# Three u units of a channel mixer in split form, and both u units ahead of both v units

### What is the reference?

```
D_MODEL, SEQ, D_FF, FFN_CONV_K = 1024, 512, 2816, 3

def reference(x, ...):
    ...                                   # token mixers, merged into mix
    x = x + mix @ w_o[l]
    h2 = rmsnorm(x, norm_ffn_g[l])
    u, v = jnp.split(h2 @ w_up[l], 2, axis=-1)
    u = causal_dwconv(u, ffn_conv_w[l])
    x = x + (jax.nn.silu(u) * v) @ w_down[l]
    return rmsnorm(x, norm_final_g)
```

### What does the change do?

`U_SPLIT` names three of the eleven u units, the first of chunks 3 and 4 and the only one of chunk 5: they are no longer whole, so they get `hi` and `lo` halves like the other units, and TensorE multiplies them in three rounded matmuls per weight tile instead of a float32 one. For that, `h2_own` now holds the rounded h2 of all 68 rows and the low half of the core's own 64, and GpSimd makes a new tile `h2_lo`, the low half of all 68 rows. In chunks 1 to 4 the order of the units is u, u, v, v where it was u, v, u, v; the transposes of u follow the chunk's last v unit, those of v follow the last u unit of the next chunk, and the convolution, silu and gating move with them.

```diff
--- before.py
+++ after.py
@@ -72,6 +72,7 @@
 
 WARM_UPS, WARM_UPS_ON_X = 27, 6
 DOWN_LAG = 2
+U_SPLIT = ((3, 0), (4, 0), (5, 0))
 AHEAD = 8
 X_PARTS = ((0, 1), (1, 2), (2, 4), (4, 6), (6, KT))
 WIN_AT = 8
@@ -87,7 +88,8 @@
     units += [("wo", n, k) for k in range(2) for n in range(2)]
     down = [[("dn", j, 2) for j in range(4 * c, 4 * c + 4, 2)] for c in range(len(UP_W) - 1)] + [[("dn", FT - 2, 1), ("dn", FT - 1, 1)]]
     for c, w in enumerate(UP_W):
-        units += [("up", side, c, h) for h in range(2 * w // CH) for side in "uv"]
+        halves = range(2 * w // CH)
+        units += [("up", side, c, h) for h in halves for side in "uv"] if c == 0 else [("up", side, c, h) for side in "uv" for h in halves]
         if c >= DOWN_LAG:
             units += down[c - DOWN_LAG]
 
@@ -130,7 +132,7 @@
 
 def is_whole(n):
 
-    return UNITS[n][0:2] in (("up", "u"), ("br", 2))
+    return UNITS[n][0:2] in (("up", "u"), ("br", 2)) and not (UNITS[n][0] == "up" and UNITS[n][2:4] in U_SPLIT)
 
 
 SPLITS = [sum(not is_whole(m) for m in range(n + 1)) for n in range(NU)]
@@ -200,12 +202,14 @@
             put(first, u + 1, ("turn", "u%d" % c), ("taps", c), ("conv", c))
             put(first, u + 2, ("turn", "v%d" % c), ("silu", c), ("gated", c), ("gated_hi", c), ("gated_lo", c))
             continue
-        put(first, u + 2, ("turn", "u%d" % c), ("taps", c))
-        put(before, u + 2, ("conv", c))
-        put(first, u + 3, ("turn", "v%d" % c))
-        put(before, u + 3, ("silu", c))
-        put(first, u + 4, ("gated", c), ("gated_hi", c))
-        put(before, u + 4, ("gated_lo", c))
+        at = max(u + 2, v)
+        put(first, at, ("turn", "u%d" % c), ("taps", c))
+        put(before, at, ("conv", c))
+        put(before, at + 1, ("silu", c))
+        at = UNIT_NO["up", "u", c + 1, 2 * UP_W[c + 1] // CH - 1]
+        put(first, at, ("turn", "v%d" % c))
+        put(first, at + 1, ("gated", c), ("gated_hi", c))
+        put(before, at + 1, ("gated_lo", c))
 
     steps = [("hi", 0), ("lo", 0), ("norm", 0, 2), ("sq", 0, 2), ("hi", 1), ("lo", 1), ("norm", 2, 4), ("add", 1, 2), ("sq", 2, 4),
              ("hi", 2), ("lo", 2), ("norm", 4, 6), ("add", 2, 4), ("sq", 4, 6), ("hi", 3), ("lo", 3), ("norm", 6, KT), ("add", 4, 6),
@@ -386,7 +390,8 @@
         with ExitStack() as s:
             h2_f = sb("h2_f", [P, KT, ROWS], F, s)
 
-            h2_own = sb("h2_own", [P, KT, 2 * OWN], R, s)
+            h2_own = sb("h2_own", [P, KT, ROWS + OWN], R, s)
+            h2_lo = sb("h2_lo", [P, KT, ROWS], R, s)
 
             with ExitStack() as s_uv:
                 u_tok = sb("u_tok", [ROWS, 2, CH], F, s_uv)
@@ -554,7 +559,7 @@
         tanh_done = sem("tanh_done")
         mix_done, mix_hi_done, mix_lo_done = sem("mix_done"), sem("mix_hi_done"), sem("mix_lo_done")
         x2_done, x2_sq, x2_root = sem("x2_done"), sem("x2_sq"), sem("x2_root")
-        h2_f_done = sem("h2_f_done")
+        h2_f_done, h2_lo_done = sem("h2_f_done"), sem("h2_lo_done")
         cmp_out_done = sem("cmp_out_done")
         h2_own_hi, h2_own_done, own2_done, ident2_done = sem("h2_own_hi"), sem("h2_own_done"), sem("own2_done"), sem("ident2_done")
         g_fin_loaded = sem("g_fin_loaded")
@@ -737,8 +742,10 @@
                         pool.wait_ge(c_pv, 1)
                         pool.tensor_tensor(ident2, ident[:, 0:OWN], ident[:, OWN:P], ALU.add).then_inc(ident2_done, 1)
                     pool.wait_ge(h2_own_hi, m + 1)
-                    pool.tensor_tensor(h2_own[:, ms, OWN:2 * OWN], h2_f[:, ms, HALO:ROWS], h2_own[:, ms, 0:OWN].bitcast(F), ALU.subtract) \
+                    pool.tensor_tensor(h2_own[:, ms, ROWS:], h2_f[:, ms, HALO:ROWS], h2_own[:, ms, HALO:ROWS].bitcast(F), ALU.subtract) \
                         .then_inc(h2_own_done, 1)
+                    if m == 1:
+                        pool.tensor_tensor(h2_lo[:, :, :], h2_f[:, :, :], h2_own[:, :, 0:ROWS].bitcast(F), ALU.subtract).then_inc(h2_lo_done, 1)
 
         @block.tensor
         def _(pe):
@@ -904,7 +911,7 @@
                     op.then_inc(unit_done, 1)
                 elif u[0] == "up":
                     wide = UP_W[u[2]]
-                    if u[1] == "u":
+                    if is_whole(n):
                         whole = raw_of(n)[:, 0:width(n)].rearrange("p (k m) -> p k m", m=wide)
                     else:
                         hi, lo = parts(wide)
@@ -916,13 +923,17 @@
 
                         pe.wait_ge(uv_done, 2 * (u[2] - 2) + "uv".index(u[1]) + 1)
                     each = UNIT // wide
-                    pe.wait_ge(h2_f_done if u[1] == "u" else h2_own_done, 2 if u[3] or wide < CH else 1)
+                    if u[1] == "u" and not is_whole(n):
+                        pe.wait_ge(h2_lo_done, 1)
+                    pe.wait_ge(h2_f_done if is_whole(n) else h2_own_done, 2 if u[3] or wide < CH else 1)
                     for k in range(each):
                         kk = each * u[3] + k
                         if u[1] == "v":
 
-                            op = wide_last(kk, (b[:, 0:wide], h2_own[:, kk, :], hi[:, k, :]),
-                                           (b[0:OWN, 0:wide], h2_own[:, kk, 0:OWN], lo[:, k, :]))
+                            op = wide_last(kk, (b[:, 0:wide], h2_own[:, kk, HALO:], hi[:, k, :]),
+                                           (b[0:OWN, 0:wide], h2_own[:, kk, HALO:ROWS], lo[:, k, :]))
+                        elif not is_whole(n):
+                            op = acc3(b[0:ROWS, 0:wide], h2_own[:, kk, 0:ROWS], h2_lo[:, kk, :], hi[:, k, :], lo[:, k, :], kk == 0, kk == KT - 1)
                         else:
                             op = pe.matmul(b[0:ROWS, 0:wide], h2_f[:, kk, :], whole[:, k, :], start=kk == 0, stop=kk == KT - 1)
                     op.then_inc(unit_done, 1)
@@ -1310,7 +1321,7 @@
                     elif w[0] == "h":
                         m = int(w[1])
                         act.wait_ge(h2_f_done, m + 1)
-                        copy(h2_own[:, 4 * m:4 * m + 4, 0:OWN], h2_f[:, 4 * m:4 * m + 4, HALO:ROWS]).then_inc(h2_own_hi, 1)
+                        copy(h2_own[:, 4 * m:4 * m + 4, 0:ROWS], h2_f[:, 4 * m:4 * m + 4, :]).then_inc(h2_own_hi, 1)
                 elif kind == "taps":
 
                     c = step[1]
```

### Where does the old version spend its time?

The page is one execution under the profiler, slowest core; times in us unless marked ns, Lnnn a source line. Parts: engine busy times, 40 slices in busy tenths (PEclk is TensorE's granted clock), DMA queues, the critical chain, the costliest instruction groups (busy, mean ns, idle before and its releaser), DMA issues.

```text
span 333.3 us, 4452 instructions; the slowest of 8 cores (331.4 to 333.3 us)
## 1 busy us (share of the span) xinstructions
PE 318.6 (96%) x1637; PEld 216.4 (65%) x1637; DVE 244.8 (73%) x348; ACT 205.4 (62%) x261; POOL 18.6 (6%) x22
## 2 busy tenths in 40 slices
PE   8999999999999999987999999999999999999991
PEld 8888876887887676654667666545545535555760
DVE  0597589668663985888788887979579848485973
ACT  2585659665443468663767776435378666566664
POOL 1005000000000000000620000000220000000000
PEclk9999999999999999997999999999999999999998
DMA  7999999043031999969996788917999999999401
GB/s 143 299 313 305 341 322 344 30 126 106 20 128 61 317 322 322 302 211 313 319 326 205 219 252 285 310 59 247 315 316 346 356 339 339 338 345 355 142 0 31
DMA packets 13168, 81.41 MB, mean 244 GB/s; under 512 B 1564, under 2 KB 2012, under 8 KB 4315
## 3 DMA queue, kind: packets, MB, share of 16 engines
q1 hardware_dynamic: 13147, 81.13, 75.3%
HBM read 80.86 MB, written 0.26 MB: 243 GB/s over the span
## 4 chain that ended last, share of the span: by engine, by line
PE 83%; DVE 10%; issue 3%; ACT 3%; DVEq 0%; POOL 0%; ACTq 0%; POOLq 0%
PE acc L747 11%; PE acc L748 10%; PE acc L749 10%; PE acc L927 6%; PE out L927 4%; PE out L785 3%; PE out L1090 3%; PE turn L967 3%; PE score L946 2%; PE score L943 2%; PE acc L756 2%; DVE lo_h L1368 2%; PE acc L757 1%; DVE w_lo L1368 1%; PE out L747 1%
## 5 line engine op out<-in xcount | busy, mean ns | idle before, releaser
L1368 DVE TENSOR_TENSOR w_lo<-raw,w_hi 128x2048 fp32r<-128x2048 f32 (+1 forms) x31 | 65.8, 2127 | 19.4 <-ACT w_hi L1131 18.5
L1131 ACT ACTIVATE w_hi<-raw 128x2048 fp32r<-128x2048 f32 (+1 forms) x31 | 54.7, 1771 | 24.7 <-PE acc L749 12.2
L1259 ACT ACTIVATE p_f<-p_f,top 68x512 f32<-68x512 f32 x24 | 17.4, 724 | 18.6 <-DVE top L1534 18.1
L747 PE MATMUL acc<-w_hi,hw_hi 128*68 128x512 f32 x68 | 27.7, 408 | 0.0
L748 PE MATMUL acc<-w_hi,hw_lo 128*68 128x512 f32 x68 | 27.3, 402 | 0.0
L1368 DVE TENSOR_TENSOR lo_more<-raw_more,w_hi 128x2048 fp32r<-128x2048 f32 x9 | 20.6, 2289 | 4.5 <-ACT w_hi L1131 3.9
L749 PE MATMUL acc<-w_lo,hw_hi 128*68 128x512 f32 x56 | 22.0, 393 | 0.0
L1131 ACT ACTIVATE w_hi<-raw_more 128x2048 fp32r<-128x2048 f32 x9 | 17.2, 1910 | 3.1 <-PE acc L749 1.7
L1368 DVE TENSOR_TENSOR w_lo<-raw,hi_x 128x2048 fp32r<-128x2048 f32 (+1 forms) x8 | 17.2, 2153 | 0.7 <-ACT hi_x L1131 0.2
L1131 ACT ACTIVATE hi_x<-raw 128x2048 fp32r<-128x2048 f32 (+1 forms) x8 | 14.5, 1810 | 3.3 <-PE acc L749 3.3
L1531 DVE CUSTOM_DVE_ANT_0 p_f<-score,alibi 68x512 f32<-68x512 f32 x16 | 11.0, 687 | 5.7 <-PE score L1069 3.1
(11 more groups left out here) (371 smaller groups left out, 784.3 us busy)
## 6 DMA issues: line engine op xcount, KB each, us to landing
raw<-units SPq DMA_DIRECT2D x38, 1024.0 KB, 11.4
raw_more<-units SPq DMA_DIRECT2D x15, 1024.0 KB, 11.3
raw_h<-units SPq DMA_DIRECT2D x8, 1024.0 KB, 10.5
raw_x<-units SPq DMA_DIRECT2D x6, 1024.0 KB, 13.2
raw<-units SPq DMA_DIRECT2D x6, 512.0 KB, 13.3
raw_last<-units SPq DMA_DIRECT2D x2, 1024.0 KB, 11.9
x_t<-xt SPq DMA_DIRECT2D x3, 580.0 KB, 13.1
w_sb<-w SPq DMA_DIRECT2D x2, 512.0 KB
```

The lines of the kernel that those rows point to most:

```text
L747: pe.matmul(to, hi, whi, start=first, stop=False)
L1131: return act.activation(dst, src, ACT.Copy, **kw)
L1259: act.activation(p, p, ACT.Exp, scale=slope(i), bias=top[:, i:i + 1], accum_out=sums[:, i:i + 1]).then_inc(exp_done, 1)
L1368: dve.tensor_tensor(lo_of(n)[:, part], raw_of(n)[:, part], hi_of(n)[:, part].bitcast(F), ALU.subtract).then_inc(w_lo_done, 1)
```

### How fast was the old version?

| | |
|---|---|
| median of the runs | 335.56 us (335.35 at the lowest) |
| the profiled execution's own time | 335.11 us |
| its span on the slowest core | 333.3 us |
| spans of the 8 cores | 331.4 to 333.3 us |
| TensorE busy | 318.6 us (96%) |
| VectorE busy | 244.8 us (73%) |
| ScalarE busy | 205.4 us (62%) |
| VectorE busy, 290 to 300 and 300 to 310 us | 7.34 and 6.43 of 10 us |
| DMA share, 230 to 310 us | 0.99 to 1.00 |
| bytes moved | 81.41 MB, 244 GB/s over the span |

### What was expected?

The prediction took TensorE to set the pace in the channel mixer: 335.6 us less 1.9 for the split and 0.3 for the grouping gave 333.4, put at 333.2 us, range 331.2 to 336.0.

### Faster or slower?

The kernel now needs 3.1% more time.

The changed kernel takes 346.05 us (median; 344.98 to 346.39) against 335.63 us for the kernel before on the same chip: 1.031 times as long, 95% interval 1.0289 to 1.0333. It is 10.4 us slower, where 2.4 us less was forecast.

The account below looks back on a forecast made before the run.

Parts of the forecast that it names:

- 1.9 us of TensorE work taken off by the split: Channel mixer: split u units (3, 0) and (4, 0) save 0.64 us each, (5, 0) about 0.6; together 1.9 us.
- the grouping of u and v units: Chunks of the channel mixer: one change of matmul kind fewer in each of four, 0.08 us each, counted as 0.3 us.
- the wait at the last down units: At the end: TensorE waits for a late down unit's low half; the chain moves forward with u units, about 2 us.
- the transfers were put at nothing: DMA engines, full from 230 to 310 us: bytes stay and the last transfers land some 8 us ahead of use.
- The 5 us counted for GpSimd's low half of h2: GpSimd: making the low half of h2 takes 5 us, by its 2.44 us for half the size.
- a way to a slower kernel: At the end: the late down unit's rounding and subtraction queue up, 4.2 us less the 2.2 saved: 337.6 us.

### Why was the prediction wrong?

The forecast was about 2.4 us less, from 1.9 us of TensorE work taken off by the split and 0.3 by the grouping of u and v units, with the wait at the last down units moving forward by as much. The kernel became 10.4 us slower. Two steps failed: the transfers were put at nothing, and the last down units were taken to follow TensorE.

**The main cause: a load that the reordering moved behind a waiting one.** The code issues the transfer of `xw`, which the residual sum needs, right after the load of unit v (1, 0), the first v unit of chunk 1. The new order puts the second u unit of chunk 1 ahead of v (1, 0); the slot of that u unit comes free only at 226.8 us, and the single load queue, which issues in order, holds everything behind it from 210.4 us on. `xw` was issued at 227.66 us instead of 209.91 and landed at 241.25; TensorE, whose next work in order needs the sum, waited 3.0 to 5.7 us on every core. With the load of `xw` alone put back ahead of that unit the changed kernel took 337.23 us, 2.0 more than the kernel before on the same chip, so 8.4 of the 10.4 us hang on this load; and in the kernel before, the exchange of the two loads alone made TensorE wait 2.9 to 6.8 us and the spans 5.4 to 9.4 us longer, core by core. This is the step that failed first: the prediction put the transfers at nothing, because their bytes stay and the last ones land ahead of use. It did not read which loads the new order of units moves: the order list is also the order of the load queue, and a transfer that isn't a unit was tied to a place in it.

**The wait costs more than its length.** The matmuls before the wait start 0.23 us apart; those after it, 0.43. Granted clock, share of full speed, is the column behind the busy times (windows of the changed kernel, slowest core; columns are the stretch, its length, then busy us of PE, PEld, DVE, ACT and POOL, the granted clock, DMA share and GB/s):

```profile
225.00:237.00 12.00, 11.90 (x51) 6.29 (x49) 9.27 (x8) 6.08 (x6) 0.00 (x0) 1.00 0.64 198
237.00:242.00 5.00, 0.00 (x0) 0.00 (x0) 0.65 (x1) 0.00 (x0) 0.00 (x0) 0.87 1.00 301
242.00:250.00 8.00, 7.85 (x22) 3.52 (x23) 3.37 (x4) 2.84 (x4) 2.43 (x1) 0.65 1.00 330
```

After an idle stretch of 5 us the clock is at its lower level of 1.2 GHz for a while: the granted clock is 0.50 from 242.15 to 245.42 us and 1.00 again, which is 2.4 GHz, from 249.96 us, and 0.65 is a mean of the two. The way from the transposes to the first u unit takes 3.07 us instead of 1.65, a whole u unit 4.54 instead of 3.43: 1.4 + 1.1 = 2.5 us on this core, behind a wait of 5.24. On the four cores that ended last the wait and the lower clock behind it come to 7.0 to 8.1 us. The Trainium skill, TensorE: Matmul & The Clock Gate, "What's actually happening", says that the reduced clock is the default state and that activity releases it; the 0.87 in the stretch of the wait and the 0.65 behind it agree.

**The gain by TensorE's work came nearly as forecast.** The split was to save 1.9 us in three u units, and the grouping 0.3. From start to start the three units take 2.76, 2.78 and 2.82 us in the changed kernel with `xw` loaded early, and 3.43, 3.43 and 3.45 with the same order and no unit split: 1.94 us less, so the term of the split was right. With the new order, no unit split and `xw` loaded early, the stage from the first u unit to the first down unit after chunk 5 takes 78.16 us against 78.36, so the grouping gives 0.2. With the split and the new order, and `xw` early, that stage takes 76.59 us on every core, 1.77 less: 0.37 is lost again at the transposes on either side of v of chunk 5, which take 1.06 and 0.21 us to the next matmul instead of 0.81 and 0.09. The 5 us counted for GpSimd's low half of h2 were 1.33 in the trace, off the path.

**The end went the other way.** This is the second step that failed. The prediction read a wait at the last down units and let its chain move forward with the u units, by 2 us. That wait was only 0.27 to 0.31 us in the kernel before, although the chain showed VectorE there for 2.21 us: the chain shows the work that ended last, not how long TensorE stood still. TensorE before the change, core 2:

```profile
322.12 0.51 PE L946 MATMUL score<-w_hi,a_t 128*128 128x512 f32 x1 [0.27 <-DVE w_lo L1368]
```

With the change, TensorE waits 1.69, 1.06 and 0.96 us there on five of the cores, and the stage takes 14.44 to 14.47 us on all eight against 10.5. On cores 1, 2 and 4 the granted clock falls behind the first of these waits, and the other two shrink to 0.27 to 0.43 us each. Core 2, in the columns of the windows above:

```profile
326.70:330.25 3.55, 3.16 (x9) 1.63 (x7) 3.11 (x5) 1.72 (x5) 0.00 (x0) 0.52 0.00 0
```

The stage is no longer for the lower clock, so it is not TensorE that sets its length. What does, in ScalarE's timeline of the changed kernel, slowest core:

```profile
321.14 0.47 ACT L1142 ACTIVATE u_tok<-out,st 68x256 f32<-68x256 f32 x1
321.50 1.92 ACT L1142 ACTIVATE hi_x<-raw_more 128x2048 fp32r<-128x2048 f32 x1
325.53 0.42 ACT L1142 ACTIVATE a_t<-a_f 128x256 fp32r<-128x256 f32 x1 [2.11 <-DVEq L1723]
325.85 0.50 ACT L1142 ACTIVATE u_c<-turn,cols_sb 128x64 f32<-128x64 f32 x2
326.25 0.47 ACT L1142 ACTIVATE v_tok<-out,rstd 128x256 f32<-128x256 f32 x1
326.60 1.92 ACT L1142 ACTIVATE w_hi<-raw 128x2048 fp32r<-128x2048 f32 x1
```

and in VectorE's:

```profile
318.41 2.29 DVE L1379 TENSOR_TENSOR lo_more<-raw_more,w_hi 128x2048 fp32r<-128x2048 f32 x1 [0.25 <-DVE u_c L1708]
320.62 2.29 DVE L1379 TENSOR_TENSOR lo_x<-raw_x,w_hi 128x2048 fp32r<-128x2048 f32 x1
322.82 2.29 DVE L1379 TENSOR_TENSOR w_lo<-raw,w_hi 128x2048 fp32r<-128x2048 f32 x1
325.02 0.42 DVE L1721 TENSOR_TENSOR a_f<-turn,u_c 128x256 f32<-128x256 f32 x1
```

The gating of chunk 4 (`a_f`) now stands behind three subtractions that follow one another without a gap from 318.4 us. ScalarE's next instruction is the rounding of that gate (`a_t`), so ScalarE stands idle for 2.11 us, and with it what is queued behind: the taps, the evacuation of v of chunk 5 that TensorE waits for, and the rounding of the late down unit. The Trainium skill, Perfetto Trace Analysis, "Tensor Engine Instruction", states that ScalarE and VectorE take their instructions strictly in order; the 2.11 us in which a ready evacuation (v's last matmul starts at 322.62 us) isn't begun agree. The wait itself is not new; what is new is its place. ScalarE before the change, core 2:

```profile
314.62 0.42 ACT L1131 ACTIVATE a_t<-a_f 128x256 fp32r<-128x256 f32 x1 [2.23 <-DVEq L1712]
```

There it ended at 314.62 us, before the last matmul of v of chunk 5 had started (315.03 us), so the evacuation of v did not stand ready behind it.

Both parts of the change feed this. With only the split, in the old order, the last stage took 12.72 us, with 0.79 us of waiting ahead of it. With only the new order, `xw` early and no unit split, it took 11.90; with the units of chunks 3 and 4 split as well, 12.75 to 12.91; with all three split, 14.43 to 14.48. Added in this order, the later gating costs 1.4 us, the pairs of chunks 3 and 4 together about 1.0 and that of chunk 5 about 1.6. The three subtractions ahead of the gate stand there with the order alone too, but then TensorE waits for the evacuation of v only 0.47 us on most cores. The prediction named a way to a slower kernel, the added pairs of rounding and subtraction queueing up at the end for 4.2 us less the 2.2 saved, 337.6 us. What is left once `xw` is loaded early, 337.23 us, is close to that, but in part by luck: the later gating, which it did not name, has its share.

**The sum of what was found**, core 2: 0.50 earlier in the span (a difference between executions: over all runs this core came to that point between 233.7 and 236.1 us), 5.49 of waiting, 1.43 on the way to the first u unit, -1.62 in the channel mixer, 3.94 at the last down units, 0.06 behind them: 9.8 us, which is 343.1 - 333.3.

### What carries over to other kernels?

An order list that drives the compute can drive the load queue too: before reordering it, read in the timeline of the queue where it stands still, which slot it waits for, and which small transfers are tied to a place behind it. A transfer with an early reader is best issued ahead of the first load that waits for a slot. Work taken from the busiest engine is a gain only if the engines that take it over have room at the end as well: look there for an instruction that blocks its queue while it waits for another engine, and take the length of a wait from the idle time of the engine, not from the chain.

### What did the runs show of the hardware that was not expected?

A load of 272 KB issued behind two unit loads of 1 MB took 13.59 us to land, and 12.74 in the kernel before with two loads exchanged, no less than a unit's own 11.5 us (median): in both, the small transfer landed no sooner than a large one does. And what the lower clock took from the work right behind the wait was the same on all cores, whether they had stood idle for 3.02 us or for 5.69: 3.01 to 3.08 us on the way to the first u unit, instead of 1.65.
